# Scan outputs head by head over two chunks, squares by halves, and another order of turned blocks

### What is the reference?

```python
def _rmsnorm(x, g):
    xf = x.astype(jnp.float32)
    y = xf * lax.rsqrt(jnp.mean(xf * xf, axis=-1, keepdims=True) + RMS_EPS)
    return (y * g.astype(jnp.float32)).astype(x.dtype)
...
    def step(S, inp):
        r_t, w_t, k_t, v_t, kk_t, kka_t = inp
        sa = jnp.einsum('bhvk,bhk->bhv', S, -kk_t)
        S = (S * w_t[:, :, None, :] + sa[..., None] * kka_t[:, :, None, :]
             + v_t[..., None] * k_t[:, :, None, :])
        y = jnp.einsum('bhvk,bhk->bhv', S, r_t)
        return S, y
```

### What was edited?

`outputs` takes a token tile in place of a chunk: for each head it issues the product with `r_Arb` for both chunks, then that with `r_Ark` for both. The semaphore `scan_part` is counted once for a tile. The square sum of a row in norms 1, 2, 3, 5 and "g" is made in two halves of 512 columns, each as soon as its half of X is added; an Identity adds eps to the first half's sum, and the root takes that as its bias. In all norms that turn blocks, all eight of the first tile's come before the second tile's.

```diff
--- before.py
+++ after.py
@@ -223,6 +223,7 @@
         gn_eps = small[:, 61:62]
         bns = small[:, 8:8 + 48]
         bna = small[:, 56:60]
+        half_ss, first_ss = small[:, 8:12], small[:, 12:14]
         wend = small[:, 64:96]
         bonus = small[:, 96:128]
         gst = small[:, 128:224]
@@ -389,7 +390,14 @@
 
         def first_sum(t):
 
-            return TT * NORMS.index(4) + 2 * t + 1
+            return sums(3, TT - 1) + 2 * t + 1
+
+        PARTED = (1, 2, 3, 5, "g")
+
+        def sums(m, t):
+
+            before = sum(2 * TT if v in PARTED else TT for v in NORMS[:NORMS.index(m)])
+            return before + (2 if m in PARTED else 1) * (t + 1)
 
         def part(b):
 
@@ -631,12 +639,23 @@
                     if version == 0:
                         act.wait_ge(sem(f"x_in{t}"), 16)
                         act.wait_ge(sem("zeros"), 1)
-                    else:
-                        act.wait_ge(x_part, 4 * (version - 1) + 2 * t + 2)
-                    act.activation(tiles(slot(4), 2)[:, t, :], Xv[:, t, :], ACT.Square, scale=D ** -0.5,
-                                   accum_out=ss[:, t:t + 1]).then_inc(sem("norm_ss"), 1)
-                    act.wait_ge(sem("norm_ss"), TT * nth(m) + t - 1)
-                    act.activation(std[:, t:t + 1], ss[:, t:t + 1], ACT.Sqrt, bias=eps).then_inc(sem("norm_std"), 1)
+                        act.activation(tiles(slot(4), 2)[:, t, :], Xv[:, t, :], ACT.Square, scale=D ** -0.5,
+                                       accum_out=ss[:, t:t + 1]).then_inc(sem("norm_ss"), 1)
+                        act.wait_ge(sem("norm_ss"), sums(m, t))
+                        act.activation(std[:, t:t + 1], ss[:, t:t + 1], ACT.Sqrt, bias=eps).then_inc(sem("norm_std"), 1)
+                        continue
+                    for half in range(2):
+                        at = slice(512 * half, 512 * (half + 1))
+                        act.wait_ge(x_part, 4 * (version - 1) + 2 * t + half + 1)
+                        act.activation(tiles(slot(4), 2)[:, t, at], Xv[:, t, at], ACT.Square, scale=D ** -0.5,
+                                       accum_out=half_ss[:, 2 * t + half:2 * t + half + 1]).then_inc(sem("norm_ss"), 1)
+                        act.wait_ge(sem("norm_ss"), sums(m, t) - 1 + half)
+                        if half == 0:
+                            act.activation(first_ss[:, t:t + 1], half_ss[:, 2 * t:2 * t + 1], ACT.Identity, bias=eps
+                                           ).then_inc(sem("norm_first"), 1)
+                    act.wait_ge(sem("norm_first"), TT * PARTED.index(m) + t + 1)
+                    act.activation(std[:, t:t + 1], half_ss[:, 2 * t + 1:2 * t + 2], ACT.Sqrt, bias=first_ss[:, t:t + 1]
+                                   ).then_inc(sem("norm_std"), 1)
 
             def gains(m, dst, gain, shift=None):
 
@@ -1971,13 +1990,12 @@
                 if m in (3, 5):
                     idle(8, 7)
                 pe.wait_ge(sem("norm_xn"), TT * m + 1)
-                for j in range(4):
+                for j in range(KT):
                     turned(0, j)
                 pe.wait_ge(sem("norm_xn"), TT * m + TT)
                 for q in range(KT // 2):
-                    for t in range(TT) if q >= 2 else (1,):
-                        for j in (2 * q, 2 * q + 1):
-                            ins = turned(t, j)
+                    for j in (2 * q, 2 * q + 1):
+                        ins = turned(1, j)
                     ins.then_inc(sem("norm_tp"), 1)
                 before = KT * sum(v < m for v in (0, 1, 3, 4))
                 return lambda k: pe.wait_ge(sem("norm_h"), before + k + 2) if k % 2 == 0 else None
@@ -2355,18 +2373,21 @@
                         ins = pe.matmul(o, r_PS[rows, t, h, 0, :], r_Arbb[rows, t, h, :, :], start=True, stop=True)
                     ins.then_inc(sem("GR_mm"), 1)
 
-                def outputs(c, banks):
-
-                    t, rows, _ = chunk(c)
-                    if c % 2 == 0:
-                        for bank in banks:
-                            cleared(bank)
+                def outputs(t, banks):
+
+                    for bank in banks:
+                        cleared(bank)
                     for h in range(HEADS):
-                        o = ps[rows, banks[h % 2], HD * (h // 2):HD * (h // 2 + 1)]
-                        pe.matmul(o, r_Arb[rows, t, h, :], r_PS[rows, t, h, 1, :], start=False, stop=False,
-                                  skip_group_check=True)
-                        ins = pe.matmul(o, r_Ark[rows, t, h, :], r_v[rows, t, HD * h:HD * (h + 1)], start=False,
-                                        stop=c == 0, skip_group_check=True)
+                        at = slice(HD * (h // 2), HD * (h // 2 + 1))
+                        for c in (2 * t, 2 * t + 1):
+                            _, rows, _ = chunk(c)
+                            pe.matmul(ps[rows, banks[h % 2], at], r_Arb[rows, t, h, :], r_PS[rows, t, h, 1, :],
+                                      start=False, stop=False, skip_group_check=True)
+                        for c in (2 * t, 2 * t + 1):
+                            _, rows, _ = chunk(c)
+                            ins = pe.matmul(ps[rows, banks[h % 2], at], r_Ark[rows, t, h, :],
+                                            r_v[rows, t, HD * h:HD * (h + 1)], start=False, stop=c == 0,
+                                            skip_group_check=True)
                     return ins
 
                 def outputs_carried(c, banks):
@@ -2374,7 +2395,7 @@
                     _, rows, tok = chunk(c)
                     pe.wait_ge(sem("Z"), c)
                     pe.wait_ge(sem("GR"), c)
-                    pe.wait_ge(sem("scan_part"), c + 2 if c > 1 else 2)
+                    pe.wait_ge(sem("scan_part"), 4 if c > 1 else 2)
                     for h in range(HEADS):
                         f, j = head(h)
                         ins = pe.matmul(ps[rows, banks[h % 2], HD * j:HD * (j + 1)], r_rt[f, j, tok],
@@ -2388,8 +2409,7 @@
                 added(1, 7, False).then_inc(sem("scan_part"), 1)
                 pe.wait_ge(sem("PS"), 8)
                 carry(2, (0, 1))
-                outputs(0, (2, 3))
-                outputs(1, (2, 3)).then_inc(sem("scan_part"), 1)
+                outputs(0, (2, 3)).then_inc(sem("scan_part"), 1)
                 carried(1, 7)
                 t, rows, _ = chunk(3)
                 for h in range(HEADS):
@@ -2400,8 +2420,7 @@
                 added(2, 4, False).then_inc(sem("scan_part"), 1)
                 outputs_carried(1, (2, 3))
                 carried(2, 4)
-                outputs(2, (0, 1)).then_inc(sem("scan_part"), 1)
-                outputs(3, (0, 1)).then_inc(sem("scan_part"), 1)
+                outputs(1, (0, 1)).then_inc(sem("scan_part"), 1)
                 outputs_carried(2, (0, 1))
                 outputs_carried(3, (0, 1))
```

### What did one profiled run look like?

The page is one execution under the profiler, slowest core; times in us unless marked ns, Lnnn a source line. Parts: engine busy times, 40 slices in busy tenths (PEclk is TensorE's granted clock), DMA queues, the critical chain, the costliest instruction groups (busy, mean ns, idle before and its releaser), DMA issues.

```text
span 1171.0 us, 21890 instructions
## 1 busy us (share of the span) xinstructions
PE 1050.1 (90%) x9609; PEld 889.1 (76%) x9622; DVE 481.3 (41%) x739; ACT 471.1 (40%) x638; POOL 364.6 (31%) x87
## 2 busy tenths in 40 slices
PE   6999999999999998999999999999999875556555
PEld 5899889899889988889879999997978543333333
DVE  2053331001128576432367877768342732121213
ACT  5445355535557762223154443336642411111112
POOL 4878747887880423302000000001843000000000
PEclk9999999999999998999999999999999888777887
DMA  9755564566553450000249988975527569999994
GB/s 358 243 180 181 180 197 144 180 197 197 179 179 111 135 172 2 4 4 8 70 144 352 346 325 300 337 261 176 180 72 292 234 261 421 421 421 422 422 422 189
DMA packets 100156, 260.98 MB, mean 223 GB/s; under 512 B 6368, under 2 KB 61024, under 8 KB 85232
## 3 DMA queue, kind: packets, MB, share of 16 engines
q1 hardware_dynamic: 94752, 249.78, 58.5%
q10 hardware_dynamic: 5328, 10.09, 2.5%
HBM read 258.80 MB, written 1.05 MB: 222 GB/s over the span
## 4 chain that ended last, share of the span: by engine, by line
PE 76%; DMA 13%; DVE 5%; ACT 3%; issue 1%; SPq 1%; POOL 0%; DVEq 0%; ACTq 0%; POOLq 0%
PE ps L1890 18%; PE ps L1891 18%; PE ps L1892 18%; DMA w_e<-in_w_expert_up 13%; PE ps L2650 4%; PE ps L2258 2%; PE ps L2267 2%; PE ps L1968 2%; PE ps L2271 1%; PE ps L2072 1%; ACT arena L636 1%; SPq L513 1%; PE ps L2366 1%; PE ps L2183 1%; PE ps L2368 1%
## 5 line engine op out<-in xcount | busy, mean ns | idle before, releaser
L578 POOL TENSOR_TENSOR wlo<-raw,whi 128x2048 fp32r<-128x2048 f32 x74 | 341.7, 4632 | 494.7 <-DVE diag L1072 253.5
L1890 PE MATMUL ps<-Hh,whi 128*128 128x256 f32 x832 | 237.9, 286 | 0.8 <-DVE Hl L1567 0.8
L1892 PE MATMUL ps<-Hh,wlo 128*128 128x256 f32 x832 | 236.2, 284 | 0.0
L1891 PE MATMUL ps<-Hl,whi 128*128 128x256 f32 x832 | 236.1, 284 | 0.0
L626 ACT ACTIVATE whi<-raw 128x2048 fp32r<-128x2048 f32 x116 | 219.2, 1908 | 26.4 <-PE ps L1892 20.4
L1890 PEld LDWEIGHTS ps<-Hh,whi 128*128 128x128 f32 x832 | 160.4, 193 | 1.7 <-issue 1.0
L1891 PEld LDWEIGHTS ps<-Hl,whi 128*128 128x128 f32 x832 | 160.3, 193 | 0.9 <-issue 0.2
L1892 PEld LDWEIGHTS ps<-Hh,wlo 128*128 128x128 f32 x832 | 160.3, 193 | 0.0
L2650 PE MATMUL ps<-w_e,arena 128*32 128x256 f32 x896 | 74.6, 468 | 73.9 <-DMA w_e<-in_w_expert_up 68.7
L2650 PEld LDWEIGHTS ps<-w_e,arena 128*32 128x32 f32 x896 | 36.1, 134 | 106.0 <-DMA w_e<-in_w_expert_up 72.1
L1890 PE MATMUL ps<-whi,Fh 128*128 128x512 f32 x256 | 100.2, 391 | 0.0
(11 more groups left out here) (392 smaller groups left out, 1778.1 us busy)
## 6 DMA issues: line engine op xcount, KB each, us to landing
raw<-in_ffn_w SPq DMA_DIRECT2D x64, 1024.0 KB, 5.7
w_e<-in_w_expert_up SPq DMA_DIRECT2D x32, 1024.0 KB, 17.9
w_e<-in_w_expert_down SPq DMA_DIRECT2D x32, 1024.0 KB, 18.3
arena<-in_w_ada SPq DMA_DIRECT2D x24, 1024.0 KB, 7.4
w_e<-in_w_expert_gate SPq DMA_DIRECT2D x24, 1024.0 KB, 23.5
raw<-in_sgu_w_in SPq DMA_DIRECT2D x16, 1024.0 KB, 6.5
raw<-in_rwkv_w_rkv SPq DMA_DIRECT2D x12, 1024.0 KB, 5.3
raw<-in_sgu_w_out SPq DMA_DIRECT2D x8, 1024.0 KB, 4.9
```

Source lines behind the costliest of these rows:

```text
L578: pool.tensor_tensor(wlo[n % RING][:, :], raw[n % RING][:, :], whi[n % RING][:, :].bitcast(F32), ALU.subtract).then_inc(lo_done, 1)
L1890: pe.matmul(o, sh, mh, start=start, stop=False, skip_group_check=True)
L1891: pe.matmul(o, sh, ml, start=False, stop=False, skip_group_check=True)
L1892: return pe.matmul(o, sl, mh, start=False, stop=stop, skip_group_check=True)
```

### How long did it take before?

| | |
|---|---|
| median of 3 runs | 1170.92 us (1170.25 to 1171.1) |
| the profiled execution's own time | 1172.88 us |
| its span | 1171.0 us |
| TensorE matmul busy | 1050.1 us (90%) |
| VectorE, ScalarE, GpSimd busy | 481.3, 471.1, 364.6 us |
| share of TensorE in the chain that ended last | 76% |
| share of transfers in that chain | 13% |

### What was predicted before the run?

Where the change acts, TensorE or a serial chain through it was taken as the bound. Scan outputs 6.8 + start 1.0 + later norms 1.0 - end 0.4 = 8.4 us gained, giving 1162.5 us, range 1160.5 to 1166.5.

### Did it help?

Run time went down by 0.86%.

The changed kernel takes 1163.39 us (median of 5 runs, 1160.41 to 1183.63), the kernel before 1171.1 us (median of 5, 1170.25 to 1175.57). The medians are 7.7 us apart. One run of the changed kernel, 1183.63 us, fell in a slower state and is left out of the ratio, which is 0.9914 with a 95% interval of 0.9893 to 0.9935; that is about 10 us or 0.9% less.

What follows compares the result with a forecast made beforehand.

Steps and rivals of the forecast that it cites:

- the outputs of the scan: Scan, two token tiles: 56 ns a record becomes 30 ns, 7.2 us becomes about 3.8, 6.8 us gained in all.
- Two halves adding into one bank: Scan outputs: strongest way to end slower, the halves not overlapping in one bank, with other losses 1174.0 us; slower 0.02.
- The start: First norm: four first-tile blocks, 8 records, move into the wait before the 5.15 us of turned blocks; 1.0 us gained.
- Later norms: Five norms after the start: new block order and squares by halves gain 0.2 us each, 1.0 us in all.
- Closing the pause between the tiles: Later norms: TensorE waits only 0.17 us between the tiles, so the new block order can save little.
- The later first pair: Later norms: the new block order delays the first turned pair for ScalarE by about 0.7 us.
- The end: Final norm on ScalarE: another Identity of about 0.29 us and a second accumulator read lose about 0.4 us.
- Later stages pass the gain on: After the scan: feed-forward full on TensorE, expert loads released by its progress, so the 8.4 us sum should carry through.

### Why was the prediction right, and where it missed?

The forecast was 1162.5 us (1160.5 to 1166.5); 1163.39 us was measured, and 1161.91 us when the same kernel was timed again.

- **The main cause, the outputs of the scan: right in mechanism and size.** The forecast took 56 ns a record from the old order and 30 ns from the routine beside it, whose neighbouring heads change quadrant, and got 6.8 us for two tiles. Measured: 7.1 us became 3.78 us a tile, and the scan with what follows it up to the next norm became 6.54 us shorter. With the outputs alone changed the kernel took 1163.84 us beside 1170.86 us (ratio 0.992, 0.9891 to 0.995), which is nearly all of the change's 0.9914. That it is the shared quadrant and not the adding to columns just written was shown by an order that keeps the quadrant and changes the columns and the bank: 56 ns a record still, 1171.22 us. This agrees with the Trainium skill, page "TensorEngine Tiling (Array Packing)", section "Key Properties": different tiles of the array can load weights and multiply in parallel. The trace's number beside it is 29.5 ns for 56 ns.
- **Two halves adding into one bank don't hinder each other: right.** That was the forecast's strongest way to a slower kernel (its stated costs, 0.7 us in five norms and 0.4 us at the end, add up to 1174.8 us and not to the 1174.0 us given); the outputs ran at 29.5 ns a record with both chunks of a head in one bank.
- **The start, 1.0 us gained by turning four blocks earlier: wrong.** The failed step was reading 5.15 us of turned blocks on the chain of waits as time to be won. They ran beside ScalarE's and VectorE's work on the first weights, which takes nearly as long: from ScalarE's start on the weights to the first wide product it is 5.16 us before and 5.16 us after (10.60 to 15.76 us). The blocks only changed places on the chain with the weights, and TensorE waited 3.2 us. The rate taken, 5.15 us for 24 records, was that of the lower clock besides: the same 24 records take 2.94 us in the norm before the second feed-forward. Behind the wait the granted clock was 0.53 from 15.5 to 22 us, and the first add to X came 2.0 us later in the profiled execution. When the same kernel was profiled again, the fall was shorter (0.74) and that add came 0.9 us later than before the change.
- **A clock effect that the forecast didn't have.** The stretch at 1.2 GHz between 450 and 458 us was gone with the change (0.96 granted over 415 to 460 us for 0.89), and the stretch from norm 2 to the scan was 2.4 us shorter, 0.3 us of it the norm's. In the profiled execution the two clock effects nearly cancel, so that the sum came out close is in part luck. With the old order put back in the norm at the start alone, both were undone: 1.00 granted at the start and 0.64 in 450 to 458 us.
- **Later norms, 0.2 us each: right in sum, mis-sized in the parts.** Measured in the traces: norm 1 0.44 us and norm 3 0.34 us (up to the next adds to X), norm 2 0.3 us, norm 5 with its routing 0.64 us; norm 4, whose squares are not halved, lost 0.4 us. Added up, that is about 1.3 us for the 1.0 us forecast. Closing the pause between the tiles, read as 0.17 us, brought the end of norm 3's blocks 0.43 us forward (9.37 for 9.80 us after the first add). The later first pair, put at 0.7 us, was 0.43 us in norm 4 and was that norm's whole loss. The order alone gave norm 1 its gain; norm 2 and norm 3 gained as much from the halves alone as from the order alone, and not twice with both, since each closes the same gap in TensorE.
- **The end, 0.4 us lost: near in size, though the first pair of profiles hides it.** From the first of the last four adds to the end it was 0.18 us shorter (9.18 for 9.36 us), because the last adds came slowly in the kernel before (2.56 us from the first start to the last). In the four profiled kernels with the halves it is 9.18 or 9.19 us, however the adds come; in three others without them, whose adds came within 2.04 to 2.12 us, it is 8.86 to 8.92 us. Against those the halves lose 0.3 us, near the forecast.
- **Later stages pass the gain on: right.** From norm 3 to norm 5 the two kernels differ by 0.09 us. The expert part took 221.67 us before and 220.68 us after, but 219.66 to 221.67 us over all the traces, so its 1 us is not put down to the change.

### What carries over to other kernels?

Where a run of small matmuls uses one quadrant, compare the distance between starts, not the duration of a record, with a neighbouring routine that changes quadrant; interleaving independent halves is then worth what that distance says. A row on the chain of waits is worth its length only if nothing else ends just before it: look at what the next step would wait for instead. Work taken out of TensorE's way ahead of a wait can lengthen the wait, and then the granted clock has to be read there and at places far behind. At a kernel's start, check the rate of a row against the same row later on before counting with it.

### What did the runs show of the hardware?

- Alternating quadrants halves the distance between starts of 64x64 four-byte products (29.5 ns for 56 ns), also where both write the same bank. Changing only the output half (30 ns) or only the input half (28 ns) is enough.
- Where the granted clock falls went along with the order of work far ahead. With four blocks turned 3 us earlier at the start, 0.96 was granted over 415 to 460 us in 3 of 3 traces; with the old order at the start it was 0.85 to 0.89 in 5 of 5, with a stretch at 1.2 GHz after 450 us in each (granted 0.57 in 450 to 458 us in the kernel before). How the one would cause the other was not shown.
- At the start the blocks come 0.21 us apart and then 0.11 us. That step came at 10.0 to 11.4 us where TensorE had worked without a pause since 6.3 or 6.4 us (3 of 3 traces), and not before 13.7 us where it had paused 0.5 to 1.3 us between the two tiles (5 of 5).
- TensorE was busy without a break in 450 to 458 us in the kernel before (8.00 of 8.00 us), with small products, while 0.57 was granted. The fall came at 450.8 us, within a row of 128x2 products that had begun at 448.56 us; with the change the same row ran without a fall. The Trainium skill, page "TensorE: Matmul & The Clock Gate", section "What's actually happening", has the gate set by how busy the array has recently been; the start of the changed kernel fits that (3.2 us of waiting, then 0.53), but with the turned blocks alone changed 3.27 us of waiting was followed by 1.00, and the busy time of the stretch near 450 us does not show it either.
